# One accumulation bank for the convolution taps instead of two, three score banks instead of two, and a new order of stages

## The chip, the cores and the metric

The kernel runs on one core of a Trainium2 chip. The metric is the time of one execution on the device, in microseconds (us). Three executions before the change took 1985.18, 1987.20 and 1989.14 us, so the median is 1987.2 us. TensorE (PE) multiplies matrices, VectorE (DVE), ScalarE (ACT) and GpSimd (POOL) do element-wise work, and SyncE (SP) issues the weight transfers.

## The reference, cut to what matters

Two layers work on a stream of 528 tokens (16 learned ones and 512 inputs) with 1024 channels. Each layer has a mixing part and an MLP. The convolution and the attention below both start from the same projection:

```python
u = rms_norm(h, norm_mix[l])
proj = u @ w_in[l]
glu_in, q, k, v, gates = jnp.split(proj, SPLITS, axis=-1)
a = glu_in + b_glu[l]
a = a[..., :C_CONV] * jax.nn.sigmoid(a[..., C_CONV:])
a = causal_depthwise_conv(a, conv_w[l], conv_b[l])        # 31 taps for each channel
a = jax.nn.silu(layer_norm(a, conv_ln_g[l], conv_ln_b[l]))
y_conv = a @ w_pw[l] + b_pw[l]
q = apply_rope(rms_norm(q...)); k = apply_rope(rms_norm(k...))
o = diff_attention(q, k, v, lam)                          # 8 heads, two softmaxes each, their difference times v
y_attn = rms_norm(o, subln[l]) * (1.0 - lam_init)
merged = sigmoid(g_conv) * y_conv + sigmoid(g_attn) * y_attn
h = h + merged @ w_o[l]
h = h + square(relu(rms_norm(h, norm_mlp[l]) @ w_up[l])) @ w_down[l]
```

## The kernel before

Channels lie on the 128 partitions, so the 1024 channels are 8 channel tiles and one row of a tile holds 528 tokens. Every matrix product is made of three products of split operands (high and low parts), which is why TensorE has so much to do. POOL splits the weight slabs of 1 MB that SP's queue brings.

Each layer runs through these parts in order:

- **GLU loop.** A loop on each engine makes the gated input `xg`, two channel tiles a pass. TensorE makes a gate product and a value product for each channel tile, into banks 0 and 1, and 2 and 3. DVE scales the gate product (L1250), makes taps, scales the value product (L1253), multiplies with the sigmoid (L1255), and makes more taps. From the second pass on it makes 22 early taps a pass (`EARLY` = 11 for each of two channel tiles), 66 in all. TensorE may write a product's banks again once DVE has read them, and may begin stage 0 once DVE has read the last gate product.
- **Stages 0 to 4.** In stages 0 to 3 TensorE projects v, q and k of one pair of heads, token tile by token tile (5 + 5 + 5 tiles of 128 tokens in layer 0, 5 + 4 + 5 in layer 1). In stages 1 to 4 attention of the pair before is woven in: transposes of the roped q and k, scores in three groups for each head, transposes of the probabilities, the product with v, and the transposes of y. In stage 4 eight gate products take the place of the projections, each in four parts.
- **After the stages** come the layer norm of the convolution, the products with `w_pw` and `w_o`, and the MLP.

The order in the stages is written out by hand. The function `schedule` gives the steps of TensorE and ScalarE: "tile" a projection tile (or half of one), "q" and "k" the transposes, "s" a group of scores, "e" its exponentials, "t" transposes of probabilities, "pv" the product with v, "y" the transposes of the normed result, "gate" a quarter of a gate product. A key in `after` is twice the tile's number, plus one behind the tile, or the same number in its middle. In layer 1, which has one tile less, keys from 18 on are lowered by two. DVE's order stands in its own code: `rope_stats`, `subln` (norms the result of a head), `rope`, `qk_evict` (the low halves of q and k), `maxima` (of a group of scores), `combine` (both softmaxes of a head into one), `gate`, and between them `some_taps(m)`, the next m of the late taps. `ln_sums` adds up the finished convolution for the layer norm, and TensorE waits for it.

A tap is one DVE instruction over 512 tokens: accumulator = input x weight + accumulator, with the accumulator in PSUM. There are 8 x 31 = 248 a layer: 66 early ones in the loop and 182 late ones. `EARLY_TILES` = 6 is the number of channel tiles that have early taps. Two channel tiles take turns, in banks 6 and 7. DVE orders its own instructions by a semaphore: `link` marks an instruction and then waits until all marked ones but the last `back` are done:

```python
def link(self, ins, back=0):
    self.mark(ins)
    if self.off is not None or self.n > back:
        self.eng.wait_ge(self.sem, self.value(back))
```

The scores of a group of one head have one bank for each of its two softmaxes, banks 2 and 3 for every step, and TensorE waits for both exponentials of the step before. Banks 4 and 5 serve the transposes (`T_BANK`).

## Time and profile before

| what | value |
|---|---|
| median of three runs | 1987.2 us |
| the profiled execution's own time | 1989.14 us |
| its span in the profile | 1987.4 us |
| mean granted TensorE clock | 0.977 |
| TensorE matmul busy | 1860.6 us (94%) |
| VectorE busy | 1303.5 us (66%) |
| ScalarE busy | 558.7 us (28%) |
| GpSimd busy | 1127.3 us (57%) |

The span is what the profile covers from the first to the last instruction, and the time is what the device reports for the execution; they lie 1.7 us apart. Busy shares are averages over all stages. The stages of the mixing part lie at about 62 to 480 us for layer 0 and at 1052 to 1475 us for layer 1; the MLPs lie behind each.

### The profile page before, as it was taken

The numbers are of one execution on the slowest core, as the hardware profiler recorded it, in microseconds if no ns is written. First come the engines' busy times: TensorE is split into PE (matmuls) and PEld (weight loads), VectorE is DVE, ScalarE is ACT, GpSimd is POOL, SyncE is SP. The second block draws the span as 40 slices with busy tenths as digits, with TensorE's granted clock in tenths as the row PEclk, the third lists the DMA queues.
The fourth block names the chain that finished last, engine by engine and source line by source line (L and its number), as shares of the span: only waits on it lengthen the run. The fifth ranks groups of instructions, "written<-read, shape, count | busy, mean of one in ns | idle before, by whom it ended". The sixth has DMA issues, their size and how long they took to land. (4 is left out here: it accounts for less than half of the span.)

```text
span 1987.4 us, 34282 instructions
## 1 busy us (share of the span) xinstructions
PE 1860.6 (94%) x12902; PEld 1685.2 (85%) x12902; DVE 1303.5 (66%) x1840; ACT 558.7 (28%) x1721; POOL 1127.3 (57%) x1124
## 2 busy tenths in 40 slices
PE   5999999997899999999999988898978999999999
PEld 5998788887899999999989987786756778888887
DVE  6897977979664443334569979779896644444443
ACT  3124665533412210111111344554324122110100
POOL 5667433325566676666656563334345677676764
PEclk9999999999899999999999998999998999999999
DMA  3221111111312222222332211111113222222222
GB/s 145 106 78 72 43 44 43 44 44 43 125 69 95 94 85 85 96 94 99 107 107 85 85 64 44 43 43 42 45 43 128 83 87 85 106 85 102 89 91 78
DMA packets 23870, 156.37 MB, mean 79 GB/s; under 512 B 2896, under 2 KB 3280, under 8 KB 6096
## 3 DMA queue, kind: packets, MB, share of 16 engines
q1 hardware_dynamic: 21744, 147.01, 20.8%
q10 hardware_dynamic: 2016, 7.86, 1.0%
q8 instruction: 74, 1.21, 0.3%
q14 instruction: 36, 0.29, 0.0%
HBM read 150.59 MB, written 4.26 MB: 78 GB/s over the span
## 5 line engine op out<-in xcount | busy, mean ns | idle before, releaser
L579 PE MATMUL psum<-u,w_hi 128*128 128x264 f32 (+1 forms) x4480 | 918.4, 317 | 48.1 <-DVE sg L1211 19.1
L579 PEld LDWEIGHTS psum<-u,w_hi 128*128 128x128 f32 x4480 | 681.4, 190 | 107.2 <-issue 24.5
L487 POOL TENSOR_TENSOR w_lo<-w_raw,w_hi 128x512 fp32r<-128x512 f32 x448 | 646.3, 1472 | 9.3
L579 PE MATMUL psum<-u,w_lo 128*128 128x264 f32 (+1 forms) x2240 | 568.4, 314 | 0.0
L579 PEld LDWEIGHTS psum<-u,w_lo 128*128 128x128 f32 x2240 | 371.0, 191 | 25.4
L627 PE MATMUL psum<-w_hi,u 128*128 128x256 f32 (+1 forms) x1856 | 346.8, 289 | 0.0
L484 POOL TENSOR_TENSOR tick<-ones 128x1 f32<-128x1 f32 x112 | 25.4, 227 | 544.7 <-PE psum L579 537.6
L440 DVE SCALAR_TENSOR_TENSOR psum<-xg,pvec,psum 128x512 f32<-128x512 f32 x440 | 299.5, 750 | 4.1 <-DVE xg L1255 2.2
L627 PEld LDWEIGHTS psum<-w_hi,u 128*128 128x128 f32 (+1 forms) x1856 | 270.7, 176 | 8.3 <-issue 0.4
L627 PE MATMUL psum<-w_lo,u 128*128 128x256 f32 (+1 forms) x928 | 263.3, 284 | 0.0
L494 POOL TENSOR_TENSOR w_lo<-w_raw,w_hi 128x128 fp32r<-128x128 f32 x384 | 176.1, 497 | 90.9 <-ACT w_hi L846 90.9
L485 POOL TENSOR_SCALAR w_hi<-w_raw 128x2048 fp32r<-128x2048 f32 x112 | 217.1, 1938 | 0.0
L1441 DVE TENSOR_TENSOR relu<-relu 128x528 f32<-128x528 f32 (+1 forms) x64 | 80.7, 1260 | 200.5 <-ACT u L1019 102.9
L1017 ACT ACTIVATE relu<-psum 128x528 f32<-128x528 f32 (+1 forms) x64 | 38.7, 604 | 461.8 <-PE psum L579 461.8
L627 PEld LDWEIGHTS psum<-w_lo,u 128*128 128x128 f32 (+1 forms) x928 | 162.9, 176 | 4.2
L579 PE MATMUL psum<-hid_b,w_hi 128*128 128x264 f32 (+1 forms) x768 | 163.8, 322 | 0.0
L1460 DVE TENSOR_TENSOR down_tmp<-psum,r_inv 128x528 f32<-128x528 f32 (+1 forms) x64 | 44.8, 700 | 174.4 <-PE psum L579 172.9
L539 POOL TENSOR_TENSOR rtmp<-raw,tabs 128x640 f32<-128x640 f32 x16 | 26.1, 1630 | 190.8 <-ACT squares L837 188.8
L579 PEld LDWEIGHTS psum<-hid_b,w_hi 128*128 128x128 f32 x768 | 118.8, 188 | 11.6
L1461 DVE TENSOR_TENSOR h<-h,down_tmp 128x528 f32 (+1 forms) x64 | 97.1, 1518 | 10.3 <-DVE down_tmp L1460 9.7
L579 PE MATMUL psum<-hid_b,w_lo 128*128 128x264 f32 (+1 forms) x384 | 102.3, 321 | 0.0
L579 PE MATMUL psum<-cact,w_hi 128*128 128x264 f32 (+1 forms) x384 | 85.0, 331 | 17.8 <-DVE sg L1211 17.8
(165 smaller groups left out, 2093.2 us busy)
## 6 DMA issues: line engine op xcount, KB each, us to landing
w_raw<-w_slabs SPq DMA_DIRECT2D x136, 1024.0 KB, 4.8
h<-x_t SPq DMA_DIRECT2D x4, 528.0 KB, 7.5
h<-x_t ACTq DMA_DIRECT2D x1, 2112.0 KB, 10.1
h_spill<-h ACTq DMA_DIRECT2D x8, 264.0 KB, 3.5
h<-h_spill ACTq DMA_DIRECT2D x1, 2112.0 KB, 10.4
out<-h SPq DMA_DIRECT2D x8, 256.0 KB, 2.0
rows<-rows ACTq DMA_DIRECT2D x2, 512.0 KB, 4.3
pvec<-pvecs ACTq DMA_DIRECT2D x2, 156.5 KB, 3.0
```

The costliest lines, as they stand in the source:

```text
L440: return nc.vector.scalar_tensor_tensor(out=done if ends else acc, in0=x, scalar=w, in1=done if begins else acc, op0=ALU.mult, op1=ALU.add)
L484: nc.gpsimd.tensor_tensor(tick[:], ones[:, 0:1], ones[:, 0:1], ALU.mult)
L485: chain.link(nc.gpsimd.tensor_scalar(w_hi[:, b, :], w_raw[:, b, :], 1.0, 1.0, ALU.mult, ALU.mult))
L487: last = nc.gpsimd.tensor_tensor(w_lo[:, b, c:c + SLAB // 4], w_raw[:, b, c:c + SLAB // 4], w_hi[:, b, c:c + SLAB // 4], ALU.subtract)
L494: last = nc.gpsimd.tensor_tensor(w_lo[:, b, c:c + P], w_raw[:, b, c:c + P], w_hi[:, b, c:c + P], ALU.subtract)
L539: nc.gpsimd.tensor_tensor(t4[:, :, :, 0:H2], x4[:, :, :, H2:HD], mid4(tabs[:, x, 1, :, 0:H2], 4), ALU.mult)
L579: last = nc.tensor.matmul(psum[:, 2 * slot + j, 0:n], w[:, b, cut], src[:, part, kc, at0:at0 + n], start=(kc == 0 and m == 0), stop=(kc == ...
L627: last = nc.tensor.matmul(psum[0:tn, n % 2, 0:2 * P], u[:, part, kc, t0:t0 + tn], w[:, b, kc * 2 * P:(kc + 1) * 2 * P], start=(kc == 0 and ...
L1017: nc.scalar.activation(row(relu[:, j, :], layer), a_ps(layer, j), ACT.Relu).then_inc(a_free[j], 1)
L1441: link(V.tensor_tensor(relu2[:, lo:lo + n], relu[:, j, lo:lo + n], relu[:, j, lo:lo + n], ALU.mult))
L1460: announce(dve, V.tensor_tensor(row(down_tmp[:], layer), a_ps(layer, j), row(r_inv2[:], layer), ALU.mult), a_free[j], a_read(layer, A_MLP ...
L1461: ins = V.tensor_tensor(rown(h, ch, layer), rown(h, ch, layer), row(down_tmp[:], layer), ALU.add)
```

## The change

Each tap is now linked with `back` = 0: it waits for the tap before it. The two channel tiles of a pair no longer take turns; taps run through one channel tile after the other, in one bank (7). The bank set free makes a third score bank: a step of scores takes banks 2 and 3 or banks 3 and 4 in turn, TensorE waits only for the first of the two exponentials of the step before, and ScalarE makes first the one whose bank both steps share. The transposes move to banks 5 and 6, and the sums for the layer norms use banks 4 and 7. The orders in `schedule` and in DVE's code are changed: more taps in stage 0 (51 + 3 instead of 30 + 8), other places for pv, y, q, k, the scores and the maxima, and other numbers of taps between them. The number of taps and every instruction's shape stay the same.

```diff
--- before.py
+++ after.py
@@ -83,7 +83,7 @@
 
 EARLY = 11
 EARLY_TILES = 6
-LATE = [(ch + j, k) for ch in range(0, NT, 2) for k in range(EARLY if ch < EARLY_TILES else 0, TAPS) for j in range(2)]
+LATE = [(ch, k) for ch in range(NT) for k in range(EARLY if ch < EARLY_TILES else 0, TAPS)]
 HEAD_TAPS = range(PAD - META + 1, TAPS)
 
 BLOCK = {(4, 1): 0, (4, 2): 1, (4, 3): 2, (4, 4): 3, (3, 1): 4, (3, 2): 5, (3, 3): 6, (1, 1): 7,
@@ -181,17 +181,17 @@
 
         gates = iter([("gate", k, part) for k in range(EARLY_GATES) for part in range(4)])
         g = lambda n: [next(gates) for _ in range(n)]
-        return (pv + g(5) + [("q", pair)] + g(2) + [("k", pair, 0)] + g(1) + s(h0, 0) + y + e(h0, 0) + [("k", pair, 1)] + g(1) + s(h0, 1) + g(3) + e(h0, 1)
-                + s(h0, 2) + e(h0, 2) + g(3) + s(h1, 0) + g(1) + [("t", h0, 0)] + g(1) + [("t", h0, 1)] + g(1) + e(h1, 0) + g(2) + s(h1, 1) + e(h1, 1)
-                + [("pv", h0)] + g(3) + s(h1, 2) + e(h1, 2) + g(1) + [("y", h0)] + g(3) + [("t", h1, 0)] + g(1) + [("t", h1, 1)] + g(3) + [("pv", h1)] + g(1)
-                + [("last y", h1)])
+        return (g(4) + pv + g(3) + [("q", pair)] + g(1) + [("k", pair, 0)] + g(1) + s(h0, 0) + g(3) + s(h0, 1) + e(h0, 0) + [("k", pair, 1)] + g(1)
+                + s(h0, 2) + g(1) + e(h0, 1) + g(2) + e(h0, 2) + y + s(h1, 0) + [("t", h0, 0)] + g(1) + [("t", h0, 1)] + g(1) + e(h1, 0) + g(1) + s(h1, 1) + g(1)
+                + [("pv", h0)] + g(1) + e(h1, 1) + g(3) + s(h1, 2) + g(2) + e(h1, 2) + [("y", h0)] + g(2) + [("t", h1, 0)] + g(1) + [("t", h1, 1)]
+                + g(1) + [("pv", h1)] + g(2) + [("last y", h1)])
     after = {}
     if stage:
 
-        after = {-1: pv, 3: y, 4: [("q", pair)], 7: [("k", pair, 0)], 9: s(h0, 0), 10: e(h0, 0), 13: s(h0, 1), 14: e(h0, 1),
-                 16: s(h0, 2) + [("k", pair, 1)] + e(h0, 2), 19: s(h1, 0) + [("t", h0, 0)], 20: [("t", h0, 1)] + e(h1, 0), 21: [("pv", h0)] + s(h1, 1) + e(h1, 1),
-                 24: s(h1, 2) + e(h1, 2), 25: [("y", h0)], 27: [("t", h1, 0)], 28: [("t", h1, 1)]}
-    steps, n = list(after.get(-1, [])), len(b_tiles(layer))
+        after = {1: pv, 5: [("q", pair)], 7: [("k", pair, 0)], 9: s(h0, 0) + y, 10: [("k", pair, 1)] + e(h0, 0), 13: s(h0, 1), 14: e(h0, 1), 17: s(h0, 2),
+                 18: e(h0, 2), 20: s(h1, 0), 21: [("t", h0, 0)], 22: [("t", h0, 1)] + e(h1, 0), 23: [("pv", h0)] + s(h1, 1) + e(h1, 1), 25: s(h1, 2),
+                 26: e(h1, 2), 28: [("y", h0), ("t", h1, 0)], 29: [("t", h1, 1)]}
+    steps, n = [], len(b_tiles(layer))
     after = {k if k < 18 else k - 2 * (3 * NTOK - n): what for k, what in after.items()}
     for j in range(n):
         if after.get(2 * j):
@@ -318,10 +318,10 @@
         osq = small("osq", [P, 6])
         assert base <= nc.sbuf_usable_end, (base, nc.sbuf_usable_end)
         psum = ctx.enter_context(nc.psum_tensor("psum", [P, 8, 512], F32))
-        S_BANK, T_BANK, CONV_BANK = 2, 4, (6, 7)
-
-
-        ST_BANK = (6, 7)
+        S_BANK, T_BANK, CONV_BANK = 2, 5, 7
+
+
+        ST_BANK = (4, 7)
 
         SUM_BANK, SUM_COL = 6, 304
 
@@ -417,7 +417,7 @@
 
         def s_banks(step):
 
-            return S_BANK, S_BANK + 1
+            return S_BANK + step % 2, S_BANK + 1 + step % 2
 
         def s_ps(step, i):
 
@@ -433,8 +433,7 @@
             w = pvec[:, ds(first * TAPS + (V_CW + ch * TAPS + k), 1)]
             x = xg[:, ds(first + ch, 1), META + k:k + T]
             done = conv[:, ds(first + ch, 1), META:T]
-            bank = CONV_BANK[ch % 2]
-            acc = psum[:, bank:bank + 1, 0:SEQ]
+            acc = psum[:, CONV_BANK:CONV_BANK + 1, 0:SEQ]
             if k == 0:
                 return nc.vector.tensor_scalar(acc, x, w, pvec[:, ds(first + (V_CB + ch), 1)], ALU.mult, ALU.add)
             return nc.vector.scalar_tensor_tensor(out=done if ends else acc, in0=x, scalar=w, in1=done if begins else acc, op0=ALU.mult, op1=ALU.add)
@@ -443,7 +442,7 @@
 
 
             for ch, k in LATE:
-                chain.link(conv_tap(layer, 0, ch, k, k == EARLY and ch < EARLY_TILES, k == TAPS - 1), back=1)
+                chain.link(conv_tap(layer, 0, ch, k, k == EARLY and ch < EARLY_TILES, k == TAPS - 1))
                 yield
 
 
@@ -643,7 +642,7 @@
                 round_wait(pe, ROUND["k", layer, hh // 2, hh % 2])
                 if step:
 
-                    pe.wait_ge(exp_done, 2 * step)
+                    pe.wait_ge(exp_done, 2 * step - 1)
                 units = [(4, FRONT, T, S_AT[i], FRONT - TOK[4][0]) if i == "tail" else (i, 0, min(WIDTH[i], FRONT), S_AT[i], 0)
                          for i in GROUPS[n] if i == "tail" or i in q_tiles(layer)]
                 for k, (i, k0, k1, at0, m0) in enumerate(units):
@@ -853,7 +852,7 @@
 
                     act.wait_ge(t_full, ROUND["p", layer, hh - 1, 3] + 1)
                 banks = s_banks(step)
-                for c in range(2):
+                for c in (0, 1) if step % 2 else (1, 0):
                     x = hh % 2 * 2 + c
                     if n == 1:
                         nc.scalar.activation(e[:, c, E_OFF[4] + FRONT:E_OFF[4] + T], s_tail[:, c, :], ACT.Exp,
@@ -1236,13 +1235,13 @@
                     early = []
                     if not isinstance(i, int):
 
-                        early = [(ch, k) for k in range(EARLY) for ch in range(2)]
+                        early = [(ch, k) for ch in range(2) for k in range(EARLY)]
 
                     def some_early(m):
                         for _ in range(m):
                             if early:
                                 ch, k = early.pop(0)
-                                link(conv_tap(layer, i * 2 - 2, ch, k, False, k == EARLY - 1), back=1)
+                                link(conv_tap(layer, i * 2 - 2, ch, k, False, k == EARLY - 1))
                     for j in range(2):
 
                         k = i * 2 + j
@@ -1312,46 +1311,47 @@
                     h0, h1 = 2 * stage - 2, 2 * stage - 1
                     last = stage == 4
                     if stage == 0:
-                        some_taps(30)
+                        some_taps(51)
                         rope(layer, 0, 0)
-                        some_taps(8)
+                        some_taps(3)
                         continue
-                    some_taps(3 if last else 4)
+                    if not last:
+                        some_taps(1)
                     rope_stats(layer, stage - 1)
-                    if stage > 1:
-                        subln(layer, h0 - 1)
                     if last:
                         gate(layer, 0)
                     rope(layer, stage - 1, 1)
                     some_taps(1)
+                    if stage > 1:
+                        subln(layer, h0 - 1)
                     qk_evict(layer, stage - 1, "q")
-                    some_taps(1)
-                    qk_evict(layer, stage - 1, "k", 0)
-                    maxima(layer, h0, 0)
                     if last:
                         gate(layer, 1)
+                        qk_evict(layer, 3, "k", 0)
+                        some_taps(2)
+                        maxima(layer, h0, 0)
+                        gate(layer, 2)
+                        maxima(layer, h0, 1)
+                        some_taps(2)
+                        qk_evict(layer, 3, "k", 1)
                         some_taps(1)
-                        maxima(layer, h0, 1)
-                        qk_evict(layer, 3, "k", 1)
+                        maxima(layer, h0, 2)
                         some_taps(2)
-                        gate(layer, 2)
-                        some_taps(2)
-                        maxima(layer, h0, 2)
                         combine(layer, h0)
-                        some_taps(2)
+                        some_taps(3)
+                        maxima(layer, h1, 0)
+                        some_taps(1)
                         gate(layer, 3)
-                        some_taps(2)
-                        maxima(layer, h1, 0)
-                        some_taps(7)
+                        some_taps(5)
+                        maxima(layer, h1, 1)
+                        some_taps(4)
                         gate(layer, 4)
-                        maxima(layer, h1, 1)
-                        some_taps(6)
+                        some_taps(5)
                         subln(layer, h0)
+                        gate(layer, 5)
                         maxima(layer, h1, 2)
-                        gate(layer, 5)
                         some_taps(1)
                         combine(layer, h1)
-                        some_taps(6)
                         gate(layer, 6)
                         for _ in taps:
                             pass
@@ -1359,13 +1359,18 @@
                         gate(layer, 7)
                         subln(layer, h1)
                     else:
-                        some_taps(4)
+                        some_taps(2)
+                        qk_evict(layer, stage - 1, "k", 0)
+                        some_taps(1)
+                        maxima(layer, h0, 0)
+                        some_taps(1)
+                        qk_evict(layer, stage - 1, "k", 1)
+                        some_taps(2)
                         maxima(layer, h0, 1)
-                        some_taps(1)
+                        some_taps(5)
                         maxima(layer, h0, 2)
-                        qk_evict(layer, stage - 1, "k", 1)
+                        some_taps(2)
                         combine(layer, h0)
-                        some_taps(6)
                         maxima(layer, h1, 0)
                         some_taps(10)
                         maxima(layer, h1, 1)
@@ -1373,7 +1378,6 @@
                         maxima(layer, h1, 2)
                         some_taps(1)
                         combine(layer, h1)
-                        some_taps(1)
                         rope(layer, stage, 0)
                         some_taps(4)
 
```

## Rows read from the trace of the kernel before

**Rows 1.** The page's busy times: busy us (share of the span) xinstructions.
```profile
PE 1860.6 (94%) x12902; PEld 1685.2 (85%) x12902; DVE 1303.5 (66%) x1840; ACT 558.7 (28%) x1721; POOL 1127.3 (57%) x1124
```

**Rows 2.** TensorE's waits, whole trace: who waited for whom, us, times, longest us.
```profile
PE psum L579 <- DVE sg L1211: 36.9, 13, 9.2
PE psum L674 <- DVE e L1151: 21.0, 11, 3.7
...
PE psum L654 <- ACT e L864: 7.8, 10, 1.3
```

**Rows 3.** DVE's timeline, GLU loop of layer 0: start us, us, instruction, idle before.
```profile
62.41 0.71 DVE L1250 TENSOR_TENSOR glu_g<-psum,r_inv 128x528 f32<-128x528 f32 x1 [0.24 <-DVE sub_g L1271]
...
105.87 0.70 DVE L1250 TENSOR_TENSOR glu_g<-psum,r_inv 128x528 f32<-128x528 f32 x1
...
110.75 0.71 DVE L1253 TENSOR_TENSOR glu_a<-psum,r_inv 128x528 f32<-128x528 f32 x1 [0.77 <-PE psum L579]
...
113.60 4.05 DVE L440 SCALAR_TENSOR_TENSOR psum<-xg,pvec,psum 128x512 f32<-128x512 f32 x6 [0.18 <-DVE xg L1255]
117.55 0.70 DVE L1250 TENSOR_TENSOR glu_g<-psum,r_inv 128x528 f32<-128x528 f32 x1
...
129.23 0.78 DVE L1281 TENSOR_TENSOR lam<-lam 128x1 f32<-128x1 f32 x1
```

**Rows 4.** Register instructions at the taps; a dependent pair in another loop.
```profile
L440 DVEq FUSED_REGOPS  x66: 76/93/93, 63.9 to 128.2; - x66
...
734.64 0.71 DVE L1460 TENSOR_TENSOR down_tmp<-psum,r_inv 128x528 f32<-128x528 f32 x1 [1.31 <-PE psum L579]
735.51 0.78 DVE L1461 TENSOR_TENSOR h<-h,down_tmp 128x528 f32 x1 [0.16 <-DVE down_tmp L1460]
```

**Rows 5.** DVE's timeline: a run of taps; small instructions in a chain.
```profile
232.03 5.37 DVE L440 SCALAR_TENSOR_TENSOR psum<-xg,pvec,psum 128x512 f32<-128x512 f32 x8
...
238.15 0.39 DVE L1063 TENSOR_SCALAR nw_y<-nw_v 128x40 int32<-128x40 int32 x1
238.57 0.40 DVE L1064 SCALAR_TENSOR_TENSOR nw_a<-nw_y 128x40 f32<-128x40 f32 x1
```

**Rows 6.** DVE's timeline, stage 0 and start of stage 1, layer 0.
```profile
155.17 1.63 DVE L1090 TENSOR_TENSOR raw<-raw,tabs 128x1280 f32<-128x1280 f32 x1 [1.75 <-POOL rtmp L540]
...
166.59 0.53 DVE L1075 SCALAR_TENSOR_TENSOR nw_v<-ssq,eps_t 128x20 f32<-128x20 f32 x2
...
176.54 1.63 DVE L1096 TENSOR_TENSOR raw<-raw,nw_y 128x1280 f32<-128x1280 f32 x1
```

**Rows 7.** TensorE's timeline: first tile of stage 0; first key transposes, both layers.
```profile
122.16 0.40 PE L627 MATMUL psum<-w_hi,u 128*16 128x256 f32 x2
...
179.70 0.51 PE L712 MATMUL psum<-ident,raw 16*128 16x16 f32 x4 [2.91 <-DVE qk L1205]
...
1166.75 0.36 PE L712 MATMUL psum<-ident,raw 16*128 16x16 f32 x2 [3.60 <-DVE qk L1205]
```

**Rows 8.** DVE's waits: GLU loops of layers 0 and 1; stages of layer 1.
```profile
DVE glu_a L1253 <- PE psum L579: 2.6, 3, 1.0
...
DVE glu_a L1253 <- PE psum L579: 2.3, 3, 0.9
...
DVE mx L1130 <- PE psum L662: 33.7, 15, 5.2
DVE es L1144 <- ACT e L864: 6.3, 7, 1.6
```

**Rows 9.** Windows by cycle: two of layer 0, one of layer 1.
```profile
core 0: us, PE busy (x) PEld busy (x) DVE busy (x) ACT busy (x) POOL busy (x), PEclk, DMA share, GB/s
228.30:303.10 74.80, 70.06 (x577) 61.91 (x577) 59.44 (x124) 43.20 (x186) 30.36 (x60) 0.98 0.12 43
...
375.60:453.50 77.90, 72.33 (x564) 64.84 (x564) 64.36 (x130) 28.15 (x105) 30.37 (x35) 0.96 0.12 42
...
1219.30:1295.50 76.20, 66.77 (x527) 59.98 (x527) 60.94 (x117) 39.89 (x163) 27.64 (x52) 0.93 0.13 43
```

**Rows 10.** DVE's timeline: two combinations of layer 1.
```profile
1266.79 4.56 DVE L1151 SCALAR_TENSOR_TENSOR e<-e,er 128x144 f32<-128x144 f32 x4
...
1293.43 2.01 DVE L1151 SCALAR_TENSOR_TENSOR e<-e,er 128x144 f32<-128x144 f32 x4
```

## The prediction, made before the change was run

> **What bounds the kernel now.** I read the page's busy times first: TensorE (PE) is busy for 94% of the span and VectorE (DVE) for 66% [rows 1]. That average hides two kinds of stage. Through the MLP TensorE never waits for long. Through the projections with convolution and attention, the list of waits shows TensorE standing for DVE's gates and for the combined probabilities; it waits for the exponentials' bank only 7.8 us in all [rows 2]. So what the change can return by a free score bank alone is at most 7.8 us; the rest must come from the new order. The windows by cycle (one cycle is from the end of one pair's second combination to the next pair's) show the same: in layer 0 a cycle is 74.8 us with TensorE busy 70.1 and DVE 59.4; in layer 1 it is 76.2 with 66.8 and 60.9, at a mean granted clock of 0.93 [rows 9]. In layer 1 neither engine is full: both wait for each other in turn. Last I read the timeline of DVE, which carries every convolution tap, through the GLU loop and through stage 0, because the change touches each tap.
>
> **Part 1: each tap now waits for the tap before it.** Today two channels alternate in two banks, and a tap waits only for the tap before the last. Eight such taps take 5.37 us with the last one's 0.75 in it: 0.66 us from start to start [rows 5]. With one bank a tap starts when its forerunner is done. No row shows a tap waiting for a tap, so I take the nearest rows. Outside a loop: dependent small instructions of 0.39 us start 0.42 us apart, a gap of 0.03 [rows 5]. A tap there costs 0.75 + 0.03 = 0.78 us, 0.12 more than now. Inside the GLU loop the address comes from a register, and the register instruction ahead of each tap carries the wait: there are 66 of them, 93 ns each, one per tap [rows 4]. Today it runs under the tap before. Once the wait is real, it stands open: the first tap behind a gated value starts 0.18 us after its forerunner [rows 3], and another loop's dependent pair has a gap of 0.16 [rows 4]. So a tap in the loop costs 0.75 + 0.18 = 0.93 us, 0.27 more. The bounds are 0.12 (the register work stays hidden) and 0.27; I take 0.27, because the gap of 0.18 is that of this very instruction.
>
> The Trainium skill, page "VectorE: DVE Perf Modes", section "The DRAIN you can't avoid", says the opposite of this part: a Vector instruction does not start before its forerunner's pipeline is empty, and a semaphore after each of eight copies costs nothing extra. By that rule this part would be 0 us.
>
> *GLU loop.* Its three passes have 66 taps: 66 x 0.27 = +17.8 us for DVE. DVE waits for TensorE there today, and these waits go first: 2.6 us in layer 0 and 2.3 in layer 1 [rows 8]. The loop's end on DVE (129.23 today in layer 0 [rows 3]): +15.2 us in layer 0, +15.5 in layer 1. A half pass for one channel then takes about 10.8 + 11 x 0.27 = 13.8 us where TensorE needs 11.7 (today's half pass, from 105.87 to 117.55, in which DVE waits for it and it for nobody) [rows 3]. So DVE bounds this loop, and TensorE begins stage 0 not at 122.16 [rows 7] but when the last gate product (117.55 today) is out of its bank: five half passes behind 62.41. Today that is 55.1 us with 1.7 of waits, so 53.4 + 5 x 2.97 = 68.3, and with the gate product's own 0.7 it is 131.4, 9.2 later.
>
> *Stage 0 and the first key transposes.* Before rope_stats of stage 1 DVE runs 38 + 4 taps today and 51 + 3 + 1 afterwards: 55 x 0.78 - 42 x 0.66 = 42.9 - 27.7 = +15.2 us. In layer 0 this swallows DVE's wait of 1.75 us for the turned half [rows 6]: +13.4. In layer 1 there is no such wait. The keys of the first pair are roped at 176.54 + 1.6 = 178.2 today [rows 6]; they will be at 178.2 + 15.2 + 13.4 = 206.8, +28.6. Layer 1: 15.5 + 15.2 = +30.7. What hangs on them is TensorE's transposes, which already stand 2.91 and 3.60 us for DVE at this place [rows 7]. There is no cover left, so the delay passes to TensorE in full: it works for 54.6 us from 122.16 to the start of that wait, would be there at 131.4 + 54.6 = 186.0, and stands about 20 us in sum, at the query transposes first. Behind them on TensorE's queue are the tiles of stage 1; ScalarE, POOL's weight split and the weight DMAs follow TensorE and are late with it, at no price of their own. Costs: 28.6 + 30.7 = +59.3 us.
>
> **Part 2: what the later stages give back.** Taps done early are not done late: 140 per layer remain today after the first keys, 127 afterwards. A middle cycle has 33 x 0.66 = 21.8 us of taps now and 30 x 0.78 = 23.4 then, so DVE's work rises by 1.6. Against this DVE stands for the scores for 33.7 us and for the exponentials 6.3 us between the first keys and the last tap of layer 1 [rows 8], and the score banks, with the shared bank exponentiated first, and the later requests for maxima let these run side by side.
>
> - Layer 1, middle cycle: 76.2 us now, DVE's work 60.9 of it and 2 more of gaps between its instructions [rows 9]. Then 64.5, and waits of about 5.5 are left by walking both queues through the new order (key transposes to scores 3, scores of the second group 2, exponentials 0.5). That is 70: 6 back in each of three cycles, 18 us. Part of it is an accident removed: a combination that met POOL's weight split took 4.56 us where the next one took 2.01 [rows 10], and TensorE stood behind it.
> - Layer 0, middle cycle: there is one token tile more, and TensorE has about 67 to 70 us of work in 74.8 [rows 9]. It can't fall far below 71.5: 2.5 back each, 7.5 us.
> - Stage 4 in both layers: 25 taps before the second combination become 27 dearer ones (+4.6 us), against the 13.5 us in which DVE is idle in layer 0's last cycle [rows 9]. I take 2.5 back each.
> - After that combination 17 taps become 11: 17 x 0.66 - 11 x 0.78 = 2.6 back each, on the path, since TensorE waits for the sums behind them.
>
> Refund: 7.5 + 2.5 + 2.6 = 12.6 in layer 0 and 18 + 2.5 + 2.6 = 23.1 in layer 1, 35.7 in all. Its bounds are half of that, if new stalls take the place of the old (18), and 50, if nearly all waiting goes. Moving y, values and transposes among the tiles adds no instruction; it only decides which wait comes last, and is in these numbers. The MLP, the layer norm and the projections after attention don't change: 0.
>
> **Sum.** 59.3 - 35.7 = +23.6 us on the profiled execution's 1989.1 us: 2012.7. That execution is 1.9 above the median of the three runs, so the median should be 2010.8, about 2011.
>
> **The rivals.**
> - *A, the loop's register work stays hidden.* The loop's taps cost 0.12 more, not 0.27. Then DVE's loop grows by 66 x 0.12 - 2.6 = 5.3 and 5.6 us, 19.8 less than forecast: 1991. For it: the register instruction has room under a tap of 0.75. Against it: it carries the wait itself [rows 4].
> - *B, the refund is half.* The reordered requests meet new waits, or TensorE's clock, already at 0.93 in a cycle of layer 1, falls after each stall. 23.6 + 17.9 = +41.5: 2029.
> - *C, faster: waiting for one's forerunner costs nothing.* Every tap starts 0.66 after the last, waited for or not. Then the loop doesn't change, 13 early taps cost 8.6 - 1.75 and 8.6, 15.4 in all, and the refund is 36 plus some 2 more in the tails: -22, about 1966. It decides below a price of about 0.12 us per tap in the loop and 0.03 outside, where costs fall to the refund. Against it: dependent instructions show the gap of 0.03 behind their full duration while the alternating taps start 0.09 before the forerunner's end [rows 5], and 0.18 stands in the loop [rows 3]. For it: nearly all of DVE's instructions here are linked, so the rows never show the same instruction both ways. This case is what the section of the Trainium skill named above (page "VectorE: DVE Perf Modes") would give; the rows speak against it.
>
> **How the numbers follow.** Forecast 0.65 (its own range 1998 to 2024), A 0.12, B 0.12, C 0.08, and 0.03 that costs and refund cancel. Range: 1991 (case A; nearly the full refund of 50 gives 1997) to 2034 (case B and some 5 us of slow clock after the two long stalls); it leaves out C and a little of B. A measurement of this kernel tells about 0.2%, 4 us, from no change. Faster by more than that: C and the lower edge of A, 0.10. Within: 0.05. Slower: 0.85.
>
> **What would show it.** Taps outside the loop 0.78 us apart and in it 0.93 apart; the loop's end on DVE near 144.4 instead of 129.2; the first tile of stage 0 waiting on the last gate product near 131; TensorE standing some 9 us for the roped queries and 11 for the keys in stage 1 of each layer; then cycles near 71.5 and 70 us, and DVE waiting less for the scores. If taps stay 0.66 apart, the whole cost side falls and C holds. If the cycles stay at 75 and 76, the refund was wrong and the time is near 2029 or above.

## The result: 3.1% slower

The changed kernel took 2048.57 us (median of 4, 2046.73 to 2051.43) against 1988.17 us for the kernel before (median of 4 by then): ratio 1.0306, 95% interval 1.0286 to 1.0325, or +60.4 us. The forecast was 2011 us and a range up to 2034. The direction was right, the size was not.

The page of the changed kernel, busy us (share of the span) xinstructions:

```profile
span 2046.5 us, 34276 instructions
...
PE 1869.0 (91%) x12902; PEld 1691.2 (83%) x12902; DVE 1333.8 (65%) x1840; ACT 556.0 (27%) x1721; POOL 1145.4 (56%) x1124
```

TensorE is busy for 8 us more and VectorE for 30 us more than in [rows 1]; the span grew by 59. So most of the loss is standing, not work. Where it stands is found by following seven instructions that both kernels have. The table gives the us between them, per layer, as read from the timelines (columns: GLU loop; to the first roped keys; to the first stage's second combination; the next three cycles; the last combination to the sums; from there to the next layer's loop, or to the end).

| kernel, layer | loop | keys | comb. 1 | cycle 2 | cycle 3 | cycle 4 | tail | rest |
|---|---|---|---|---|---|---|---|---|
| before, 0 | 66.8 | 49.0 | 50.1 | 74.7 | 72.6 | 77.9 | 11.8 | 586.6 |
| changed, 0 | 80.6 | 60.1 | 52.0 | 75.8 | 75.2 | 81.0 | 9.3 | 588.1 |
| before, 1 | 66.5 | 46.8 | 54.1 | 76.1 | 76.1 | 75.2 | 11.9 | 528.8 |
| changed, 1 | 80.7 | 59.9 | 54.4 | 74.3 | 72.6 | 80.6 | 9.3 | 531.0 |

**The costs came nearly as forecast.** DVE's timeline of the changed kernel, end of the GLU loop and stage 0 of layer 0 (start us, us, instruction, idle before; L1249 is the L1250 of before, L1252 the L1253, L439 the L440, L1074 the L1075, L1095 the L1096):

```profile
115.62 0.71 DVE L1249 TENSOR_TENSOR glu_g<-psum,r_inv 128x528 f32<-128x528 f32 x1 [0.42 <-DVE conv L439]
...
117.23 0.76 DVE L439 SCALAR_TENSOR_TENSOR psum<-xg,pvec,psum 128x512 f32<-128x512 f32 x1 [0.18 <-DVE psum L438]
...
122.74 0.76 DVE L439 SCALAR_TENSOR_TENSOR psum<-xg,pvec,psum 128x512 f32<-128x512 f32 x1 [0.18 <-DVE xg L1254]
...
128.40 0.71 DVE L1249 TENSOR_TENSOR glu_g<-psum,r_inv 128x528 f32<-128x528 f32 x1
...
142.22 0.16 DVE L1280 TENSOR_TENSOR lam<-lam 128x1 f32<-128x1 f32 x1 [0.21 <-DVE conv L439]
...
146.55 14.21 DVE L439 SCALAR_TENSOR_TENSOR psum<-xg,pvec,psum 128x512 f32<-128x512 f32 x18
...
192.61 0.89 DVE L1074 SCALAR_TENSOR_TENSOR nw_v<-ssq,eps_t 128x20 f32<-128x20 f32 x2
193.54 0.39 DVE L1062 TENSOR_SCALAR nw_y<-nw_v 128x40 int32<-128x40 int32 x1
193.96 0.40 DVE L1063 SCALAR_TENSOR_TENSOR nw_a<-nw_y 128x40 f32<-128x40 f32 x1
...
200.65 1.62 DVE L1095 TENSOR_TENSOR raw<-raw,nw_y 128x1280 f32<-128x1280 f32 x1
```

In the loop each tap stands 0.18 us behind its forerunner, 0.93 to 0.94 from start to start, where [rows 3] had a row of six in one. In stage 0 eighteen taps take 14.21 us: (14.21 - 0.76) / 17 = 0.79 from start to start, against 0.66 in [rows 5]. The loop grew by 13.8 and 14.2 us (forecast 15.2 and 15.5; the last tap ahead of a product's read has a gap of 0.04, not 0.18) and the stretch to the first keys by 11.1 and 13.1 (forecast 13.4 and 15.2). In layer 0, 2.2 of the difference of 2.3 us are two small instructions of rope_stats, which took 1.53 and 1.50 us in the kernel before and take 0.39 and 0.40 here, where they start 26 us later. The same view of before:

```profile
167.15 1.53 DVE L1063 TENSOR_SCALAR nw_y<-nw_v 128x40 int32<-128x40 int32 x1
168.71 1.50 DVE L1064 SCALAR_TENSOR_TENSOR nw_a<-nw_y 128x40 f32<-128x40 f32 x1
```

TensorE's timeline and its list of waits from 130 to 205 us show the two things that were forecast: stage 0 waits for the last gate product (forecast 131), and in stage 1 it stands 9.4 us for the roped queries and 8.1 for the keys (forecast 9 and 11). They answer to [rows 7].

```profile
129.16 0.41 PE L626 MATMUL psum<-w_hi,u 128*16 128x256 f32 x2 [0.77 <-DVE glu_g L1249]
```

```profile
PE psum L717 <- DVE raw L1091: 9.4, 1, 9.4
PE psum L711 <- DVE qk L1204: 8.1, 1, 8.1
```

**The refund did not come.** From the first keys to the sums the forecast had -12.6 us in layer 0 and -23.1 in layer 1. The table gives +6.2 (1.9 + 1.1 + 2.6 + 3.1 - 2.5) and -2.2 (0.3 - 1.8 - 3.5 + 5.4 - 2.6). The windows by cycle of the changed kernel, to be held against [rows 9]:

```profile
core 0: us, PE busy (x) PEld busy (x) DVE busy (x) ACT busy (x) POOL busy (x), PEclk, DMA share, GB/s
254.30:330.10 75.80, 69.85 (x576) 61.79 (x576) 59.12 (x121) 43.01 (x187) 35.15 (x60) 0.98 0.13 43
...
405.30:486.30 81.00, 71.94 (x564) 64.32 (x564) 66.41 (x127) 27.37 (x99) 35.99 (x36) 0.96 0.12 42
1278.70:1353.00 74.30, 64.83 (x526) 58.24 (x526) 59.52 (x114) 39.00 (x160) 31.34 (x52) 0.98 0.12 44
```

In layer 0's second cycle TensorE is busy 69.9 of 75.8 us, where it was 70.1 of 74.8. In layer 1 the second cycle is 1.9 us shorter. The granted clock is not what holds these cycles: over the second and third cycles of both layers it was 0.98, 0.98, 0.98 and 0.95, and in the kernel before 0.98, 1.00, 0.93 and 0.96. The wait that was to go is still there. First the list of DVE's waits over the whole trace of the changed kernel, then of the kernel before:

```profile
DVE mx L1129 <- PE psum L661: 65.6, 34, 5.6
```

```profile
DVE mx L1130 <- PE psum L662: 68.0, 30, 5.2
```

DVE stands 65.6 us for scores with three banks and the new order, and stood 68.0 with two and the old. In the stretch of layer 1 that the forecast used, it is 32.1 us where [rows 8] had 33.7; only the wait for the exponentials there fell by half, from 6.3 to 3.2. Its timeline in one cycle of layer 0 of the changed kernel shows the waits as they lie (rows of the maxima):

```profile
361.92 1.18 DVE L1129 TENSOR_REDUCE mx<-psum 128x2 f32<-128x544 f32 x3 [2.79 <-PE psum L661]
...
369.89 1.23 DVE L1129 TENSOR_REDUCE mx<-psum 128x2 f32<-128x1024 f32 x1 [2.56 <-PE psum L661]
...
376.56 0.99 DVE L1129 TENSOR_REDUCE mx<-psum 128x2 f32<-128x800 f32 x1 [1.09 <-PE psum L661]
...
382.73 1.18 DVE L1129 TENSOR_REDUCE mx<-psum 128x2 f32<-128x544 f32 x3 [0.47 <-PE psum L661]
...
394.81 1.23 DVE L1129 TENSOR_REDUCE mx<-psum 128x2 f32<-128x1024 f32 x1 [1.68 <-PE psum L661]
```

They add up to 8.6 us. The same rows of one cycle of the kernel before have 3.38, 1.90, 2.68 and 0.58, together 8.5:

```profile
261.76 1.18 DVE L1130 TENSOR_REDUCE mx<-psum 128x2 f32<-128x544 f32 x3 [3.38 <-PE psum L662]
...
268.58 1.23 DVE L1130 TENSOR_REDUCE mx<-psum 128x2 f32<-128x1024 f32 x1 [1.90 <-PE psum L662]
...
274.16 0.99 DVE L1130 TENSOR_REDUCE mx<-psum 128x2 f32<-128x800 f32 x1 [2.68 <-PE psum L662]
...
297.36 0.99 DVE L1130 TENSOR_REDUCE mx<-psum 128x2 f32<-128x800 f32 x1 [0.58 <-PE psum L662]
```

### The profile page after: what moved, and what is told of

Same layout as the page of the kernel before. It is cut to its first block and busy times, and to the rows that moved or that the text cites. A ratio compares the mean times of both kernels' runs of the same rounds, so it can differ in the third digit from the quotient of the medians.

```text
span 2046.5 us, 34276 instructions
## 1 busy us (share of the span) xinstructions
PE 1869.0 (91%) x12902; PEld 1691.2 (83%) x12902; DVE 1333.8 (65%) x1840; ACT 556.0 (27%) x1721; POOL 1145.4 (56%) x1124
## 5 line engine op out<-in xcount | busy, mean ns | idle before, releaser
L439 DVE SCALAR_TENSOR_TENSOR psum<-xg,pvec,psum 128x512 f32<-128x512 f32 x440 | 332.3, 755 | 30.5 <-DVE psum L439 15.2
L626 PE MATMUL psum<-w_hi,u 128*128 128x256 f32 (+1 forms) x1856 | 349.9, 290 | 1.8 <-DVE glu_g L1249 1.8
L626 PEld LDWEIGHTS psum<-w_hi,u 128*128 128x128 f32 (+1 forms) x1856 | 274.9, 179 | 9.2 <-DVE glu_g L1249 2.2
L626 PE MATMUL psum<-w_lo,u 128*128 128x256 f32 (+1 forms) x928 | 264.9, 285 | 0.0
L493 POOL TENSOR_TENSOR w_lo<-w_raw,w_hi 128x128 fp32r<-128x128 f32 x384 | 196.3, 548 | 81.0 <-ACT w_hi L845 80.9
L1445 DVE TENSOR_TENSOR relu<-relu 128x528 f32<-128x528 f32 (+1 forms) x64 | 80.6, 1260 | 200.7 <-ACT u L1018 103.1
L626 PEld LDWEIGHTS psum<-w_lo,u 128*128 128x128 f32 (+1 forms) x928 | 165.6, 178 | 3.7
L538 POOL TENSOR_TENSOR rtmp<-raw,tabs 128x640 f32<-128x640 f32 x16 | 29.2, 1828 | 215.5 <-ACT squares L836 174.2
```

Of the source, the lines that this page charges most:

```text
L439: return nc.vector.scalar_tensor_tensor(out=done if ends else acc, in0=x, scalar=w, in1=done if begins else acc, op0=ALU.mult, op1=ALU.add)
L493: last = nc.gpsimd.tensor_tensor(w_lo[:, b, c:c + P], w_raw[:, b, c:c + P], w_hi[:, b, c:c + P], ALU.subtract)
L538: nc.gpsimd.tensor_tensor(t4[:, :, :, 0:H2], x4[:, :, :, H2:HD], mid4(tabs[:, x, 1, :, 0:H2], 4), ALU.mult)
L626: last = nc.tensor.matmul(psum[0:tn, n % 2, 0:2 * P], u[:, part, kc, t0:t0 + tn], w[:, b, kc * 2 * P:(kc + 1) * 2 * P], start=(kc == 0 and ...
L1445: link(V.tensor_tensor(relu2[:, lo:lo + n], relu[:, j, lo:lo + n], relu[:, j, lo:lo + n], ALU.mult))
```

## The experiments

All comparisons are with the kernel before, run beside them. Its median was 1989.75 us beside the first four experiments, 1991.16 beside "The same, refined" and "Taps moved into the waits, on the changed kernel", and 1990.85 beside the other four. Lengths of cycles and waits come from one profiled execution of each kernel. The change has three parts: T, the chained taps in one bank; S, the third score bank; O, the order. S needs the bank that T sets free.

**T alone.**

```diff
-LATE = [(ch + j, k) for ch in range(0, NT, 2) for k in range(EARLY if ch < EARLY_TILES else 0, TAPS) for j in range(2)]
+LATE = [(ch, k) for ch in range(NT) for k in range(EARLY if ch < EARLY_TILES else 0, TAPS)]
-        S_BANK, T_BANK, CONV_BANK = 2, 4, (6, 7)
+        S_BANK, T_BANK, CONV_BANK = 2, 4, 7
-                chain.link(conv_tap(...), back=1)
+                chain.link(conv_tap(...))
-                        early = [(ch, k) for k in range(EARLY) for ch in range(2)]
+                        early = [(ch, k) for ch in range(2) for k in range(EARLY)]
-                                link(conv_tap(...), back=1)
+                                link(conv_tap(...))
```

> The old order and the old two score banks, but each tap waits for the one before it, in one bank. Theory P (chained taps are the loss, and order plus banks give part of it back): the two loops cost 13 to 14 us each, 38 to 42 taps before the first keys 0.13 us each (5 us a layer), and of the 140 dearer taps behind them (18 us a layer) half or more is open, since the old order has no room made for them: 55 to 75 us over before. Theory Q (the new order itself is the loss, the taps only cost up to the first keys): 33 to 42 us over before.

Measured: 2052.08 us, ratio 1.0325 (1.0295 to 1.0356), +62.3 us. T alone is as large as the whole loss. Its cycles are 78.6, 78.5 and 82.0 us in layer 0 and 78.9, 76.3 and 79.2 in layer 1: on average 3.5 longer than before (0.2 to 5.9), of the 4.3 us (33 x 0.13) by which their taps grew. DVE is idle for 12 to 18 us in each of them, and yet in this order a cycle grows by most of what its taps grew. The dearer taps need not be all of it: with nearly the same matmuls TensorE is itself busy some 14 us longer in these six cycles, of the 21 by which they grew, and its mean granted clock in them is 0.91 to 0.94 where it was 0.93 to 1.00. No run here parts the slower clock from the waits that go with it. The stretches to the first keys grew by only 1.2 and 0.3 us, where 5 a layer were expected.

**O alone**, with the old taps, banks and waits.

```diff
-        return (pv + g(5) + [("q", pair)] + g(2) + [("k", pair, 0)] + ...
+        return (g(4) + pv + g(3) + [("q", pair)] + g(1) + [("k", pair, 0)] + ...
...
-        after = {-1: pv, 3: y, 4: [("q", pair)], ...
+        after = {1: pv, 5: [("q", pair)], ...
...
-                        some_taps(30)
+                        some_taps(51)
...
```

> The new order in every stage, with the old taps (two banks in turn) and the old two score banks. Theory P: the 13 taps moved ahead of the first keys cost 7 to 9 us a layer there, and cheaper cycles return about as much or more: -10 to +5 us against before. Theory Q: +15 to +30 us, because the new order makes new stalls of TensorE (query transposes behind the norm of the head before).

Measured: 2000.15 us, ratio 1.0053 (1.0035 to 1.0071), +10.4 us. It lies between the two theories: the order does not return what its 13 early taps cost. Stretches to the keys grow by 6.6 and 6.0 us, layer 0's cycles by 2.2, 2.6 and 4.5, and layer 1's go down by 1.5, down by 2.0 and up by 2.8; the tails give 3.9 and 4.0 back. From the first keys to the sums that comes to +8.3 us in layer 0 and -6.8 in layer 1, +1.5 in sum, although 13 taps a layer (8.6 us of DVE's work) are gone from there and no tap is dearer. The waits did not shrink in this order, they grew: DVE's for scores from 68.0 to 83.8 us, and TensorE's for the exponentials from the 7.8 of [rows 2] to 19.4:

```profile
DVE mx L1130 <- PE psum L662: 83.8, 43, 5.6
```

```profile
PE psum L654 <- ACT e L864: 19.4, 13, 2.4
```

**T and O**, without S (the lines against the changed kernel).

```diff
-            return S_BANK + step % 2, S_BANK + 1 + step % 2
+            return S_BANK, S_BANK + 1
-                    pe.wait_ge(exp_done, 2 * step - 1)
+                    pe.wait_ge(exp_done, 2 * step)
-                for c in (0, 1) if step % 2 else (1, 0):
+                for c in range(2):
```

> The whole change but for the third score bank: scores in the old two banks, waiting for both exponentials. The third bank alone is then the difference to the changed kernel. TensorE waits for the exponentials' bank 7.8 us in the kernel before. If the rotation earns what it can, this is 3 to 8 us slower than the changed kernel; if the rotation is idle, within 2 us of it. Theory P and Q both allow either.

Measured: 2055.50 us, ratio 1.0338 (1.0309 to 1.0366), +65.8 us. So the third score bank is worth about 65.8 - 60.4 = 5.4 us in the changed kernel, in the span of 3 to 8 expected, though the two intervals overlap. The traces show why it is no more: with the bank TensorE's waits for the exponentials fell from 19.2 to 6.5 us, and its waits for the combined probabilities rose from 17.8 to 25.1. Held against O alone, this run also gives the price of T in the new order: 65.8 - 10.4 = 55.4 us. Its six cycles are 0.9 us longer on average than those of O alone, of the 3.9 (30 x 0.13) by which their taps grew; in the old order it was 3.5 of 4.3.

**T and S**, in the old order.

```diff
-        S_BANK, T_BANK, CONV_BANK = 2, 4, (6, 7)
+        S_BANK, T_BANK, CONV_BANK = 2, 5, 7
-            return S_BANK, S_BANK + 1
+            return S_BANK + step % 2, S_BANK + 1 + step % 2
...
```

> The whole change but for the order: chained taps in one bank and three score banks in the old order. Theory P: the order is what makes room for the dearer taps, so this is slower than the changed kernel by 3 to 15 us. Theory Q: the order is the loss, so this is faster than the changed kernel by 10 us or more.

Measured: 2040.33 us, ratio 1.0257 (1.0227 to 1.0288), +50.6 us. Theory P had this slower than the change; it is about 10 us faster (50.6 against 60.4, intervals that just touch), as the order alone also said (+10.4). Theory P falls as far as the order goes, and theory Q falls by its size: the taps cost 62, not 40. In the old order S returns 62.3 - 50.6 = 11.7 us. With T alone TensorE stood 18.3 us for the exponentials, here it stands 8.7. The row of T alone:

```profile
PE psum L653 <- ACT e L863: 18.3, 11, 3.0
```

**The wait alone**: two banks in turn, as before, and only `back` dropped.

```diff
-                chain.link(conv_tap(...), back=1)
+                chain.link(conv_tap(...))
-                                link(conv_tap(...), back=1)
+                                link(conv_tap(...))
```

> The kernel before, with two banks in turn and the old order of channel tiles, but each tap waits for the one before it although it doesn't need its result. If the price is that of the wait (theory W), this costs what the taps in one bank cost, 58 to 66 us over before, with taps 0.79 us apart outside the loop and 0.93 in it. If the price is that of reading what was just written (theory R), or if a wait costs nothing, as the rule on the drain has it, taps stay 0.66 us apart and the time stays within 4 us of before.

Measured: 2049.28 us, ratio 1.0298 (1.0274 to 1.0321), +58.4 us. DVE's timeline in this kernel's loop, and a run of late taps behind it:

```profile
66.22 0.76 DVE L440 SCALAR_TENSOR_TENSOR psum<-xg,pvec,psum 128x512 f32<-128x512 f32 x1 [0.20 <-DVE psum L440]
67.16 0.76 DVE L440 SCALAR_TENSOR_TENSOR psum<-xg,pvec,psum 128x512 f32<-128x512 f32 x1 [0.18 <-DVE psum L440]
...
147.63 22.13 DVE L440 SCALAR_TENSOR_TENSOR psum<-xg,pvec,psum 128x512 f32<-128x512 f32 x28
```

The taps belong to different channel tiles and banks, so nothing is read that was just written, and in the loop a gap of 0.18 to 0.20 us still stands between them. Behind the loop 28 of them take 22.13 us, (22.13 - 0.76) / 27 = 0.79 from start to start. The price is that of the wait: 0.66 us from start to start with a wait for the tap before the last, 0.79 with a wait for the last, 0.93 to 0.96 in the loop, where a register instruction stands ahead of each tap. The Trainium skill (page "VectorE: DVE Perf Modes", section "The DRAIN you can't avoid") has it from eight tensor copies that a semaphore after each one costs nothing extra; for these instructions that does not hold. The same section says that a next instruction that is not held starts earlier, and that agrees with the trace: the taps that wait only for the one before the last start 0.09 us before their forerunner's end [rows 5].

**The wait in the GLU loop alone.**

```diff
-                                link(conv_tap(...), back=1)
+                                link(conv_tap(...))
```

> The kernel before, with the wait for the forerunner at the 66 early taps of the GLU loop alone. The loops grew by 13.8 and 14.2 us in the changed kernel. If that passes to the end in full (theory P): 26 to 30 us over before. If the stages' waits take it up (rival): 10 to 18 us.

Measured: 2010.87 us, ratio 1.0098 (1.0081 to 1.0115), +20.0 us, between the two. The loops grew by 13.2 and 14.4 us, but the stretches to the keys shrank by 3.2 and 3.1. In layer 0 the wait of 1.75 us in [rows 6] is gone. The rest lies in DVE's instructions that take another time where they start later: in layer 0 the two small ones of rope_stats take 0.33 and 0.40 us instead of 1.53 and 1.50, while a pair of taps that reads `conv` takes 3.20 instead of 1.57; in layer 1 that pair takes 1.86 instead of 2.74 and the first two of rope_stats 0.52 instead of 1.62. What makes them longer or shorter is open. By difference the late taps' wait costs 58.4 - 20.0 = 38.4 us: 364 taps at 0.13 are 47, so about four fifths of their price reaches the end.

**Taps moved into the waits for scores**, on the kernel before.

```diff
-                    some_taps(3 if last else 4)
                     rope_stats(layer, stage - 1)
...
                     qk_evict(layer, stage - 1, "k", 0)
+                    some_taps(2 if last else 4)
                     maxima(layer, h0, 0)
...
-                        some_taps(4)
+                        some_taps(7)
                         maxima(layer, h0, 1)
-                        some_taps(1)
+                        some_taps(4)
                         maxima(layer, h0, 2)
...
-                        some_taps(6)
+                        some_taps(5)
                         maxima(layer, h1, 0)
-                        some_taps(10)
+                        some_taps(8)
                         maxima(layer, h1, 1)
...
                         rope(layer, stage, 0)
-                        some_taps(4)
```

In stage 4 six taps instead of one stand ahead of the second maxima, two more ahead of the first combination, and four instead of six behind the last one.

> The kernel before, with late taps moved: out of the ends and starts of stages 1 to 4 and the tail, into the places where DVE stands for scores (4 ahead of a pair's first maxima, 7 instead of 4 ahead of the second, 4 instead of 1 ahead of the third). Theory P says that a tap costs its full time wherever DVE doesn't wait for something later than itself, and nothing where it does, so that 10 taps a stage (6.6 us) go from the first kind to the second: 25 to 50 us faster than before in all. Rival: DVE's waits for scores and TensorE's waits for DVE are one ring whose length doesn't depend on where the taps stand: within 8 us of before.

Measured: 1973.51 us, ratio 0.9910 (0.9894 to 0.9927), 17.3 us faster than before. DVE's waits in this kernel, whole trace:

```profile
DVE mx L1130 <- PE psum L662: 30.1, 34, 2.3
...
DVE nw_v L1075 <- ACT squares L837: 15.9, 7, 2.5
```

The waits for scores fell from 68.0 to 30.1 us. In the timeline four taps now stand where DVE had waited 3.38 us, and 0.81 of the wait is left:

```profile
256.34 2.72 DVE L440 SCALAR_TENSOR_TENSOR psum<-xg,pvec,psum 128x512 f32<-128x512 f32 x4
259.87 1.18 DVE L1130 TENSOR_REDUCE mx<-psum 128x2 f32<-128x544 f32 x3 [0.81 <-PE psum L662]
```

But 15.9 us of a new wait came up at rope_stats, for the squares of the last key tile: DVE now comes to the next stage before TensorE has made it. So the sign is that of theory P and the size is not. Of 38 us less standing for scores, 17 reached the end.

**The same, refined**: three taps back at each stage's end, 4 instead of 5 and 6 instead of 8 on the way to the second combination.

```diff
                         rope(layer, stage, 0)
+                        some_taps(3)
```

> The kernel before with taps in the waits for scores, refined: DVE then stood 15.9 us for the squares of the last key tiles at the starts of stages (up to 2.5 us each), so 3 taps go back to each stage's end, and 1 and 2 fewer stand on the way to the second combination, for which TensorE waits. Theory P (a tap is free only in a wait): 3 to 10 us faster than the first version with filled waits (1973.5). Rival: the waits only change places, within 3 us of it.

Measured: 1972.73 us, ratio 0.9911 (0.9896 to 0.9925). No difference from the version above:

```profile
DVE mx L1130 <- PE psum L662: 41.3, 35, 4.0
...
DVE nw_v L1075 <- ACT squares L837: 2.9, 6, 1.4
```

The wait for the squares is nearly gone, and the one for scores is 11 us longer. The rival holds: here the waits only changed places.

**The norm ahead of the rope**, on the changed kernel. In it the query transposes may take their bank only when DVE has normed the head before, since its values lie there, and the norm now stands behind the keys' rope. TensorE's timeline shows the stall and what follows it (L717 and L711 transposes, L626 projection):

```profile
350.76 1.06 PE L717 MATMUL psum<-ident,raw 128*128 128x128 f32 x8 [3.33 <-DVE y L1179]
...
352.20 0.63 PE L626 MATMUL psum<-w_hi,u 128*128 128x256 f32 x2
352.62 0.41 PE L626 MATMUL psum<-w_lo,u 128*128 128x256 f32 x1
...
355.67 0.40 PE L626 MATMUL psum<-w_hi,u 128*128 128x256 f32 x2
355.91 0.28 PE L626 MATMUL psum<-w_lo,u 128*128 128x256 f32 x1
356.12 0.42 PE L711 MATMUL psum<-ident,raw 16*128 16x16 f32 x4
```

The granted clock (PEclk) in windows of the same stretch and behind it:

```profile
352.20:354.50 2.30, 2.30 (x12) 2.30 (x12) 2.27 (x4) 0.30 (x1) 0.00 (x0) 0.50 0.00 0
355.40:359.00 3.60, 3.60 (x33) 3.44 (x32) 1.51 (x4) 1.16 (x3) 0.00 (x0) 1.00 0.00 0
```

After 3.33 us of standing, a pair of matmuls takes 0.63 us and the single one 0.41 where the granted clock is 0.50, the lower of its two levels (1.2 GHz), and from 355.3 on, at 1.00, 0.40 and 0.28. I had not followed this bank in the forecast. But standing for the norm is not new. The kernel before stood as long for it, at the transposes of y; its row, and then that of the changed kernel:

```profile
PE psum L698 <- DVE y L1180: 11.3, 4, 3.1
```

```profile
PE psum L717 <- DVE y L1179: 12.7, 5, 3.8
```

```diff
                     rope_stats(layer, stage - 1)
+                    if stage > 1:
+                        subln(layer, h0 - 1)
                     if last:
                         gate(layer, 0)
                     rope(layer, stage - 1, 1)
                     some_taps(1)
-                    if stage > 1:
-                        subln(layer, h0 - 1)
```

> The changed kernel, with the norm of the head before (subln) put ahead of the keys' rope again, where it stood before. In the changed kernel TensorE stands 12.7 us for the norm at the query transposes, 3 to 4 us each time, and its clock falls behind such a stall. If this makes the long cycles (theory S): 8 to 15 us faster than the changed kernel. If the key transposes then wait as much longer (rival): within 4 us of it.

Measured: 2054.71 us, ratio 1.0323 (1.0303 to 1.0343), +63.9 us over before where the change had +60.4, within each other's intervals. Three of the four middle cycles got 2.7 to 2.9 us shorter, one got 1.3 longer, and the last cycles grew by 6.5 and 5.0 us. The wait for the norm at the query transposes is gone, and other waits grew in its place. One is that at the key transposes, as the rival had it. The other is that for the gates in stage 4, ahead of which the norm now stands too: layer 0's last cycle has 10.4 us of it where it had 4.7. In the changed kernel the row of the gates was 35.3 us and that of the keys 16.9. Here they are:

```profile
PE psum L578 <- DVE sg L1210: 45.4, 9, 9.2
PE psum L711 <- DVE qk L1204: 25.2, 6, 8.8
```

So where the norm stands decides which cycles are long (7.1 us less in the four middle ones, 11.5 more in the last two), and the bank that I had overlooked is no cause of the loss.

**Taps moved into the waits, on the changed kernel**: 39 instead of 51 in stage 0.

```diff
-                        some_taps(51)
+                        some_taps(39)
...
                         qk_evict(layer, stage - 1, "k", 0)
-                        some_taps(1)
+                        some_taps(4)
                         maxima(layer, h0, 0)
...
-                        some_taps(2)
+                        some_taps(5)
                         maxima(layer, h0, 1)
...
-                        some_taps(10)
+                        some_taps(12)
                         maxima(layer, h1, 1)
...
                         rope(layer, stage, 0)
-                        some_taps(4)
```

> The changed kernel, with 12 taps taken out of stage 0 (39 instead of 51) and put in the three stages behind it, 3 ahead of a pair's first maxima, 3 ahead of the second, 2 ahead of the last but one and 4 fewer at the stage's end. First keys: 12 x 0.79 = 9.5 us a layer earlier. Theory P: the waits for scores (65.6 us in the changed kernel) take in 8 taps a stage, the cycles stay, 15 to 30 us faster than the changed kernel, still slower than before by the price of the chained loops and more. Rival (taps cost the same wherever they stand): within 5 us of the changed kernel.

Measured: 2030.10 us, ratio 1.0196 (1.0180 to 1.0211), +38.9 us over before where the change had +60.4. That is 21.5 us faster than the change, in the span of theory P. The first keys come 9.4 us earlier in each layer, and the stretches behind them hardly pay for it: with 33 taps instead of 25 up to the first stage's second combination and 34 instead of 30 in each of the next two cycles, they change by 0.4, 0.7 and -0.6 us in layer 0 and by 0.6, 1.1 and 2.3 in layer 1. DVE's wait for scores went from 65.6 to 29.2 us:

```profile
DVE mx L1129 <- PE psum L661: 29.2, 28, 4.4
```

## Why the prediction was wrong, step by step

- *A tap outside the loop costs 0.12 more, in it 0.27 more*: right. Measured 0.13 and 0.27 to 0.28, and the run with the wait alone shows that it is the wait.
- *The GLU loop*: +30.7 forecast, +28.0 measured. TensorE began stage 0 at 129.16, forecast 131.4.
- *Up to the first keys nothing covers the delay*: right in kind. +59.3 us forecast, 24.1 + 27.3 = 51.4 measured.
- *Part 2, what the later stages give back*: this step failed. The sum had -35.7 us; from the first keys to the sums the trace shows +6.2 - 2.2 = +4.0, and 3.7 more in the rest of the layers. Within it the tails were right (-2.6 forecast, -2.5 and -2.6 measured). The cycles were not: 7.5 + 18 us for the first three and 2.5 a layer for the fourth were to come back, and the eight stretches grew by 9.1 in sum.
- What failed in it is the sentence that DVE's waits for scores (33.7 us in layer 1, [rows 8]) would run beside its work once the banks and the order let them. They stayed at 32.1 us there, and at 65.6 of 68.0 over both layers. The run with the order alone shows that this lies in the order and not in the dearer taps: with every tap at its old price, the same stretches gave +1.5 us, and the waits for scores grew to 83.8. The dearer taps filled part of them (71.0 us with T and O), and the third bank took them to 65.6. Which of the order's moves makes the waits grow is open.
- Two things that suggest themselves are not the cause. The norm at the query transposes was left out of the walk through both queues, but the kernel before stood 11.3 us for the same norm elsewhere, and moving it gained nothing. And the dearer taps did find room in the new order (0.9 of 3.9 us a cycle); it was in the old one that 3.5 of 4.3 showed.
- *Stage 4, 25 taps become 27 dearer ones (+4.6 us)*: the count begins behind rope_stats and leaves out the 3 taps ahead of it, which the change takes away. From combination to combination 33 taps become 31, +2.4 us. The cycles grew by 3.1 and 5.4 all the same.
- *A free score bank can return at most the 7.8 us of [rows 2]*: not upheld. In the old order, with the taps chained, it returned 11.7 us: there TensorE's waits for the exponentials had grown to 18.3 us before the bank was given. In the new order they had grown to 19.2, and it returned 5.4. The bound was read from a trace in which neither the taps nor the order had changed.
- Rival C fell with the first row of the loop. Its refund would not have come either: taps at the old price in the new order, with two score banks, took 10.4 us more than before, where C had 22 less. Rival A fell too. B had the right mechanism in new waits in place of the old and stopped at half: the refund was not half but nothing.

With a refund of 0 the same sum would have been 1987.2 + 59.3 = 2046.5. That this is so near the 2048.57 measured is luck: the costs up to the keys were 7.9 us too high, and 4.0 + 3.7 us of loss behind them make up for it. Left open: what makes the rest of each layer 1.5 and 2.2 us longer (the two kernels with filled waits differ by 2.9 and 6.0 there, and run the same code in it), and why the last cycles grew by 3.1 and 5.4; of the order's single moves only the norm was tried by itself.

## What to carry to other kernels

Where two engines wait for each other in turn, idle time is room only for work that stands where the engine waits. The same 0.13 us per tap cost 3.5 of 4.3 us a cycle in one order and 0.9 of 3.9 in another, so an idle share does not tell which it will be. Count a refund only for waits that you can name one by one, with what fills them, and try a new order by itself before counting on it: here the order alone was 10 us slower. When a wait is moved or an order changed, follow each shared bank round by round, not only the data; a wait taken away at one place came back at another in three of these runs. And if a chain of equal instructions has a second, independent chain beside it, let them take turns and wait for the one before the last: here that was worth 58 us, and putting taps into the waits for scores 17 more.

## What the runs showed of the hardware

A VectorE tap of 512 columns that waits for its forerunner starts 0.04 us after its end (0.79 us from start to start, in the changed kernel and with the wait alone), and 0.18 after it in the loop, where a register instruction stands ahead of it (0.93 to 0.94). One that waits only for the tap before the last starts 0.09 before its forerunner's end (0.66, [rows 5]). With the wait alone the two share no data, and the price is the same.

The same small VectorE instruction takes different times at different places: the 128x40 one of rope_stats 1.53 us in the kernel before and 0.39 in the changed one. No run shows why.

After TensorE had stood 3.33 us, its granted clock was 0.50 from 352.20 to 354.50 us, and there a pair of matmuls took 0.63 us where it took 0.40 at 1.00.
